# Modulation rows on column tiles, channel drives over three PSUM banks and channel outputs in four parts, in the first mixers of a two-block network

### Which function is being tuned?

```python
bu = jnp.einsum('lbgh,gph->lbgp', ul.astype(jnp.complex64), b_bar)
...
_, states = lax.associative_scan(_ssm_combine, (a, bu), axis=0)
y = jnp.real(jnp.einsum('lbgp,ghp->lbgh', states, c_c))
...
out = (jnp.einsum('bnkgqs,bnskd->bnqkgd', p_band, v_band)
       + jnp.einsum('bnkgqm,bmkd->bnqkgd', p_meta, v_meta))
...
mod_c = jax.nn.silu(c_ctx) @ w_ada[l][:, :n_mod * D_MODEL] + b_ada[l][:n_mod * D_MODEL]
...
mod = jax.nn.silu(c) @ w_ada[l] + b_ada[l]
```

### What was edited?

**Modulation.** The 16 matmuls of a group become four quads. Matmul q of a quad takes 32 columns of `cc` (of which the first two are its own; `cc` gets 30 zero columns at its end) and writes partitions 32q to 32q + 31 of acc0, so that four chunks of the 2048 rows are summed in four column tiles of the array. A quad waits for four ring slots and frees four. All groups use acc0. ACT copies all 128 partitions. In place of the way through memory, PE multiplies the copied row by a constant `fold` (one where the partition modulo 32 is 0 or 1), which sums the four tiles and transposes: four matmuls with 128 stationary and 2 moving columns, three steps into the next group. DVE adds `b_ada` two steps on, and the next group's first quad waits for that. The last group's fold is in the w_out stage. Three groups stand beside heads and states now, and nine beside the channels.

**Drives.** Each pair takes two of three banks (acc1 to acc3) in rotation; the cosine matmul waits for DVE's product two drives back, the sine matmul for the cosine product of the drive before. PE's drive j stands one step ahead of DVE's products of it. The block matrices are made by ACT (16 copies of 128x128 with the mask as scale), behind the angles.

**Outputs.** DVE multiplies the states in halves of four j. PE sums in four parts of four matmuls, in four successive steps, parts three and four beside the channel tile after next. The skip term is added two steps into it.

```diff
-            banks = [side] if g.name == "w_ada" else range(4 * side, 4 * side + 4) if g.tokens > T else range(2 * side, 2 * side + 2)
+            banks = [0] if g.name == "w_ada" else range(4 * side, 4 * side + 4) if g.tokens > T else range(2 * side, 2 * side + 2)
...
+def drive_banks(k, c, j):
+    d = 2 * (8 * c + j)
+    return k.acc[1 + d % 3][:, 0:L], k.acc[1 + (d + 1) % 3][:, 0:L]
...
-    for _ in range(5):
-        yield
-    pe.wait_ge(*s.at("ssm_u", c))
-    for j in range(8):
-        if c or j:
-            pe.wait_ge(*s.at("turned", c if j else c - 1, (j - 1) % 8))
-        pe.matmul(pair[0][:, 0:L], lb1[:, j, :], t_u, start=True, stop=True)
-        pe.matmul(pair[1][:, 0:L], lb2[:, j, :], t_u, start=True, stop=True).then_inc(*s.made("tensor_done", "driven", c, j))
-        yield
...
+    for step in range(16):
+        if step == 4:
+            pe.wait_ge(*s.at("ssm_u", c))
+            pe.wait_ge(*s.at("blocks", c))
+        if 4 <= step < 12:
+            j = step - 4
+            d, (cos, sin) = 8 * c + j, drive_banks(k, c, j)
+            if d >= 2:
+                pe.wait_ge(*s.at("turned", *divmod(d - 2, 8)))
+            pe.matmul(cos, lb1[:, j, :], t_u, start=True, stop=True).then_inc(*s.made("tensor_done", "driven_cos", c, j))
+            if d:
+                pe.wait_ge(*s.at("turned_cos", *divmod(d - 1, 8)))
+            pe.matmul(sin, lb2[:, j, :], t_u, start=True, stop=True).then_inc(*s.made("tensor_done", "driven", c, j))
+        if c >= 2 and step < 2:
+            channel_out(k, c - 2, 2 + step)
+        if step >= 14:
+            channel_out(k, c, step - 14)
+        yield
...
+def channel_out(k, c, part):
...
+    pe.wait_ge(*s.at("states", c, part // 2))
+    for j in (2 * part, 2 * part + 1):
         pe.matmul(out, k.lp1[:, P * j:P * j + P], cs[:, j, :], start=j == 0, stop=False)
         mm = pe.matmul(out, k.lp2[:, P * j:P * j + P], sn[:, j, :], start=False, stop=j == 7)
...
-    own(v.tensor_tensor(lb1, k.b1[:, c:c + 1, :].broadcast_to((P, 8, P)), mask, ALU.mult))
-    own(v.tensor_tensor(lb2, k.b2[:, c:c + 1, :].broadcast_to((P, 8, P)), mask, ALU.mult))
...
+    for half in range(2):
+        part = slice(4 * half, 4 * half + 4)
+        own(v.tensor_tensor(cs[:, part, :], cs[:, part, :], w[:, part, :], ALU.mult))
+        own(v.tensor_tensor(sn[:, part, :], sn[:, part, :], w[:, part, :], ALU.mult), "states", c, half)
+        yield
...
+    if c >= 2:
+        a.wait_ge(*s.at("driven", c - 2, 7))
+    for block, b in zip(k.drives[c % 2], (k.b1, k.b2)):
+        for j in range(8):
+            a.activation(block[:, j, :], b[:, c, :], ACT.Copy, scale=k.c("group_mask")[:, j:j + 1]).then_inc(*s.made("scalar_done"))
+    s.mark("scalar_done", "blocks", c)
...
+    for step in range(16):
+        if step == 3 and g.index:
+            modulation_fold(k, g.index - 1)
+        if step in (8, 10, 13, 15):
+            first = 4 * (8, 10, 13, 15).index(step)
+            if first == 0 and g.index:
+                pe.wait_ge(*s.at("modulation", g.index - 1))
+            for c in range(first, first + 4):
+                pe.wait_ge(*s.at("weights", g.ring[c]))
+            for q, c in enumerate(range(first, first + 4)):
+                mm = pe.matmul(g.out[0][32 * q:32 * q + 32, :], k.cc[:, 2 * c:2 * c + 32], k.slot(g.ring[c]), start=c < 4, stop=c >= KD - 4)
+            mm.then_inc(*s.made("tensor_done"))
...
+def modulation_fold(k, n):
+    pe, s = k.nc.tensor, k.s
+    pe.wait_ge(*s.at("drained", "w_ada", n))
+    out = k.acc[0] if n < ADA_ROWS - 1 else k.bank[3]
+    for m in range(4):
+        mm = pe.matmul(out[:, 2 * m:2 * m + 2], k.mods_row[:, P * m:P * m + P], k.c("fold"), start=True, stop=True)
+    mm.then_inc(*s.made("tensor_done", "folded", n))
...
-    a.activation(k.mods_row[0:2, :], g.out[0], ACT.Copy).then_inc(*s.made("scalar_done", "drained", g.name, g.index))
-    a.wait_ge(*s.now("scalar_done"))
-    a.dma_start(k.io["s_mods"][:, 512 * g.index:512 * g.index + 512], k.mods_row[0:2, :]).then_inc(
-        *s.landed("mods_out", "mods_out", g.index))
+        a.wait_ge(*s.at("folded", g.index - 1))
+    a.activation(k.mods_row[:, :], g.out[0], ACT.Copy).then_inc(*s.made("scalar_done", "drained", g.name, g.index))
...
-    beside(lockstep([heads(k), states(k)]), 19, groups[:5])
+    beside(lockstep([heads(k), states(k)]), 19, groups[:3])
     barrier(k, me, "heads")
...
-           72, groups[5:])
+           74, groups[3:])
```

More of the change, by code:

```diff
@@ L1177, in channels_tensor @@
+    if c >= 6:
+        for part in (2, 3):
+            channel_out(k, c, part)
+            yield
+def channel_out(k, c, part):
+    pe, s, out = k.nc.tensor, k.s, k.bank[3][:, 0:L]
+    w, cs, sn, t_u, tmp = k.turning[c % 2]
+    if part == 0 and c:
         pe.wait_ge(*s.at("ssm_y", c - 1))
-    pe.wait_ge(*s.at("states", c))
-    for j in range(8):
+    pe.wait_ge(*s.at("states", c, part // 2))
+    for j in (2 * part, 2 * part + 1):
         pe.matmul(out, k.lp1[:, P * j:P * j + P], cs[:, j, :], start=j == 0, stop=False)
```

103 lines of the change are left out of this document (49 added, 54 removed).

### What does the profiler show before the change?

One profiled execution on the slowest core, in us unless ns is written; L12 is line 12 of the kernel. 1 busy time (PEld: TensorE's weight loads), 2 busy tenths in 40 slices (PEclk: granted clock), 3 DMA queues, 4 the chain that ended last, 5 costly groups with the idle time before them and its releaser, 6 DMA issues.

```text
span 4327.2 us, 70988 instructions
## 1 busy us (share of the span) xinstructions
PE 4011.6 (93%) x28228; PEld 3563.3 (82%) x28228; DVE 2745.4 (63%) x5263; ACT 1819.6 (42%) x3379; POOL 137.1 (3%) x148
## 2 busy tenths in 40 slices
PE   8988889999999999999979989888798998999998
PEld 7534459999999888888878888888765998999998
DVE  5667666765666566648766676776744757656654
ACT  4244335554454422225433343343422545544544
POOL 0000000000000000000011111111000000000000
PEclk9999989999999999999999999999899999999999
DMA  6742235566666588856742222221632755656653
GB/s 188 235 125 77 68 90 160 168 195 194 193 195 217 154 261 256 255 156 209 213 121 58 67 72 60 69 60 51 185 98 86 241 164 146 194 194 193 195 195 133
DMA packets 383401, 669.51 MB, mean 155 GB/s; under 512 B 44098, under 2 KB 77635, under 8 KB 382685
## 3 DMA queue, kind: packets, MB, share of 16 engines
q1 hardware_dynamic: 329280, 597.83, 45.9%
q10 hardware_dynamic: 53788, 67.14, 4.7%
HBM read 634.84 MB, written 29.41 MB: 154 GB/s over the span
## 4 chain that ended last, share of the span: by engine, by line
PE 53%; DVE 9%; ACT 2%; issue 1%; ACTq 1%; POOL 0%; DMA 0%; DVEq 0%; POOLq 0%
PE acc L609 11%; PE acc L610 11%; PE acc L611 11%; PE acc L651 4%; PE bank L1967 2%; PE bank L1958 2%; PE bank L609 2%; PE bank L610 2%; PE bank L611 2%; PE bank L1965 1%; PE bank L2457 1%; PE acc L1763 1%; DVE weights_lo L584 1%; DVE level_masks L1620 0%; DVE arena L1797 0%
## 5 line engine op out<-in xcount | busy, mean ns | idle before, releaser
L584 DVE TENSOR_TENSOR weights_lo<-weights_ring,weights_hi 128x512 fp32r<-128x512 f32 x1760 | 1207.8, 690 | 973.2 <-ACT weights_hi L569 970.6
L569 ACT ACTIVATE weights_hi<-weights_ring 128x512 fp32r<-128x512 f32 x1760 | 1104.2, 630 | 1346.9 <-PE acc L611 1116.8
L610 PE MATMUL acc<-arena_halves,weights_hi 128*128 128x256 f32 (+2 forms) x3584 | 1037.2, 289 | 0.0
L609 PE MATMUL acc<-arena_halves,weights_lo 128*128 128x256 f32 (+1 forms) x3392 | 984.1, 290 | 23.1 <-DVE weights_lo L584 23.1
L611 PE MATMUL acc<-arena_halves,weights_hi 128*128 128x256 f32 (+1 forms) x3392 | 980.3, 289 | 0.0
L610 PE MATMUL acc<-moving_halves,weights_hi 128*128 128x256 f32 x3008 | 839.4, 279 | 0.0
L609 PE MATMUL acc<-moving_halves,weights_lo 128*128 128x256 f32 (+1 forms) x2816 | 789.7, 280 | 41.4 <-DVE weights_lo L584 41.0
L611 PE MATMUL acc<-moving_halves,weights_hi 128*128 128x256 f32 (+1 forms) x2816 | 785.8, 279 | 0.0
L610 PEld LDWEIGHTS acc<-arena_halves,weights_hi 128*128 128x128 f32 x3584 | 679.0, 189 | 15.1 <-issue 0.5
L609 PEld LDWEIGHTS acc<-arena_halves,weights_lo 128*128 128x128 f32 x3392 | 642.1, 189 | 41.3 <-DVE weights_lo L584 14.7
L611 PEld LDWEIGHTS acc<-arena_halves,weights_hi 128*128 128x128 f32 x3392 | 641.8, 189 | 14.8
(11 more groups left out here) (491 smaller groups left out, 5246.4 us busy)
## 6 DMA issues: line engine op xcount, KB each, us to landing
weights_ring<-in_w_in SPq DMA_DIRECT2D x624, 256.0 KB, 3.0
weights_ring<-in_w_ff SPq DMA_DIRECT2D x512, 256.0 KB, 3.0
weights_ring<-in_w_ada SPq DMA_DIRECT2D x384, 256.0 KB, 3.1
weights_ring<-in_w_up SPq DMA_DIRECT2D x256, 256.0 KB, 2.9
weights_ring<-in_w_down SPq DMA_DIRECT2D x256, 256.0 KB, 3.2
weights_ring<-in_w_out SPq DMA_DIRECT2D x128, 256.0 KB, 3.1
weights_ring<-in_w_branch SPq DMA_DIRECT2D x96, 256.0 KB, 3.3
s_state<-arena ACTq DMA_DIRECT2D x36, 256.0 KB, 3.3
```

Source lines behind the costliest of these rows:

```text
L569: a.activation(whi, k.slot(g.ring[kc]), ACT.Copy).then_inc(*s.made("scalar_done", "high", n))
L584: v.tensor_tensor(wlo, k.slot(g.ring[kc]), whi.bitcast(F32), ALU.subtract).then_inc(*s.made("vector_done", "low", n))
L609: pe.matmul(g.out[m], wlo[:, cols], xhi, start=first, stop=False, skip_group_check=g.shared)
L610: pe.matmul(g.out[m], whi[:, cols], xlo, start=False, stop=False, skip_group_check=g.shared)
```

### How fast was the old version?

| | us |
|---|---|
| median of three runs | 4357.66 |
| the three runs | 4357.66, 4361.27, 4327.44 |
| profiled execution | 4328.47 |
| its span | 4327.2 |
| first part of the mixers (heads, states) | 153 to 232 |
| second part (channels, attention) | 232 to 615.4 |

### What did the forecast say?

It took w_ada's matmuls on TensorE to end the first part, and TensorE and VectorE to take turns in the second, neither full. Second part -49, first -12, w_out +1 sum to -60: 4268.5, called 4270 us, range 4215 to 4335.

### What happened to the run time?

The kernel now needs 1.3% less time.

The changed kernel takes 4306.76 us (median of 9 runs, 4279.58 to 4311.35), the kernel before 4357.66 us (median of 9, 4327.44 to 4388.43). The ratio is 0.987, 95% interval 0.983 to 0.991: faster, by 1.3%. The forecast was 4270, its range 4215 to 4335.

What follows compares the result with a forecast made beforehand.

Steps and rivals of the forecast that it cites:

- (a): Second part, modulation matmuls: 36 quads of 2.5 us, 90 us in place of 116.8.
- (b): Second part: nine folds on TensorE at 1.5 us each, 14 us.
- (c): Second part: the rest of TensorE's work, drive pairs and output matmuls included, stays at 204 us.
- (d): Second part: TensorE's idle time falls from 62.6 to 25.6 us, as waits before drives and first output matmuls go.
- this rival: Quads: tiles all run side by side, 1.04 us a quad, VectorE's 286.5 us binds; 4226 us, chance 0.27.
- handed back in new waits: TensorE's queue: folds, quads and drives wait for other engines or loads, 50 of 60 us lost; 4318 us, chance 0.12.
- The clock rival: Second part: shorter modulation work lowers the granted clock; whole gain gone at 0.75; 4400 us at 0.63, chance 0.05.
- (e): Second part: VectorE loses 18 us of block products, is busy 249 us; the 18 us are hidden behind TensorE.
- (f): Second part: ScalarE gets 128 copies of 128x128, 32 us in all, costed at nothing.
- (g): First part: a new chain of addition, quads and loads ends it near 220 us, 12 us less.
- (h): w_out stage: a fold of 1.3 us replaces two transposes of 0.3 us on a full TensorE, 1 us more.

Runs made afterwards that it cites:

- quads on one tile: Changed kernel with all four matmuls of a quad going to the same column tile: 4359.85 us, first part 89.3, second part 396.3.
- channels alone: Kernel before with only the channels' half of the change, its old modulation matmuls all on acc0: 4323.22 us, second part 351.2.
- modulation alone: Kernel before with only the modulation half of the change (quads, folds, three and nine groups): 4352.71 us, second part 385.7.
- Two banks: Changed kernel with two drive banks (acc2, acc3) in place of three, still one step ahead: 4326.88 us, second part 359.2.
- attention first: Changed kernel with attention's strands ahead of the channels' in TensorE's order: 4271.93 us, second part 339.6.
- three undos: Changed kernel with, one at a time, two drive banks, outputs whole, or blocks on VectorE: 4326.88, 4305.58, 4276.76 us.
- folds apart: Changed kernel with the folds of the first two groups in acc1 and acc2: 4300.36 us, first part 60.8.
- the last kernel: Changed kernel with both folds of the first two groups in acc1 and acc2 and attention ahead in TensorE's order: median 4265.66 us, ratio to before 0.984.

### Why was the prediction right and where it was not?

The direction and the place held, and the second part's length. The terms under it did not, so that the length is in part luck. The sum (4268.5) lies 39 us under the profiled execution (4307.55): 15 of them arose in the mixers (-46 in place of -61), 24 outside them. By its steps, for the second part:

| term | forecast, us | measured, us |
|---|---|---|
| (a) quads | 90 | 45.1 |
| (b) folds | 14 | 12.9 |
| (c) rest of TensorE | 204 | 216.1 |
| (d) idle of TensorE | 25.6 | 70.3 |
| length | 334 | 344.4 |

(a) was mis-sized: a quad is 1.07 us at full clock, not 2.1. I had let a tile's second pass overlap only with the next tile's first; the trace has the first passes of all four within 0.03 us, and a quad only 0.04 to 0.05 us longer than one matmul. The Trainium skill, page TensorE: Matmul & The Clock Gate, section Measured speedup vs the span model, has a pack as long as one matmul plus some 4 ns a tile; from the 1.02 us of a matmul here that is an estimated 1.03, and the trace agrees to 0.04 us. The Trainium skill, the same page's section The mechanism (Part 3), speaks of the order of starts and ends and draws the tiles overlapping; that order would keep a tile waiting for a whole pass was my inference, and it is what failed. The quads on one tile show that this rival's mechanism was right. Its time (4226) was not, since it made VectorE the bound at 286.5 us, and the part is 344 long with VectorE idle for 95.

(d) is the step that failed. It left 25.6 us with 62.6 as the upper bound, and 70.3 were measured. "The 29.1 us before L1171 go" was true of that row and false of the sum: 56.2 us stand before the sine drive instead. I looked at what a bank waits for and not at what is queued behind the waiting instruction: with three banks the second matmul of a pair waits on a product that VectorE reaches after attention's turn, and attention's own matmuls are behind it. This is the case "handed back in new waits", in another place than its three. The runs of the halves split the miss. The channels alone leave TensorE idle for 44.2 us, 18 less than before where 37 were forecast. The modulation alone leaves it idle for 93.7, 31 more than before, where the sum had counted every microsecond of shorter matmuls as gained. Two banks show that the third bank still is worth some 15 us. What the queue behind the sine drive costs is less than its 56 us of waits suggest: attention first took 22 of them away and gained 5 to 8.

(c) is 12 us over, and the clock is enough for that (204 x 0.90 / 0.82 is 224). The clock rival came half true: 0.82 over the part, above its deciding 0.75. In all ten traces with quads side by side the second part has 0.77 to 0.85, in the four without 0.89 to 0.94 (before twice, channels only, one tile). What the low clock costs and what it would take to hold it, no run shows.

(e) held: 249 us, hidden, and taking it back cost nothing. So did (f): 128 copies are 38 us where 32 were taken, from 0.30 us start to start, and they delay nothing that shows.

```profile
L1277 ACT ACTIVATE arena<-arena,consts_sb 128x128 f32<-128x128 f32 x64 | 19.1, 390 | 0.0
```

The parts of the outputs were priced at 7.9 us in (d) and are worth 28, the most of the three undos. Cut to pieces, they let drives and attention through between them where the 8.16 us wait stood once a channel. That row was in hand, and times eight it is 65. It is VectorE's wait; the sum went by TensorE's idle time, in which I took only the waits before the outputs themselves.

(g) gave 7 of 12 us. The chain was the one forecast, addition, quads, loads, and from the addition to the end of the last quad it took 13.7 us where 13 were forecast. But the second addition came at 210.75, not 206, having waited for the fold. The quads in it took 1.94 us, at the lower clock. Rows of TensorE and VectorE in order of time:

```profile
208.85 1.86 PE L1317 MATMUL acc<-consts_sb,mods_row 128*128 128x2 f32 x8 [0.71 <-ACT mods_row L1327]
...
210.75 0.17 DVE L1341 TENSOR_TENSOR mods<-acc,params_sb 128x8 f32<-128x8 f32 x1 [4.75 <-PE acc L1317]
...
218.50 1.94 PE L1304 MATMUL acc<-weights_ring,cc 128*32 128x512 f32 x8 [2.09 <-DMA weights_ring<-in_w_ada]
222.47 1.93 PE L1304 MATMUL acc<-weights_ring,cc 128*32 128x512 f32 x8 [2.03 <-DMA weights_ring<-in_w_ada]
```

(h) was not measured by itself. From the mixers' end to the span's end the runs at the quicker pace (below) have 3707 to 3721 us, before 3712; 1 us can't be seen in that.

So the errors of (a) and (d) were of 45 us each and of opposite sign. The total of the part came out 10 us off, which is luck and says little for its terms. Of the signs named beforehand the length of the second part (325 to 345) and VectorE's waits for the cosine drive (10.5 us, the longest 1.9) came true. TensorE over 90% busy (it is 80%), 2.1 to 2.5 us a quad and the end of the first part by 224 (225.2) did not, and a quad near 0.9, named as a sign of being wrong, is what came.

### What carries over to other kernels?

Where two engines hand work to each other in lockstep, the gain of an extra buffer can't be read from the wait that goes (29 us here, 15 gained); look also at what is queued behind the next blocked instruction. Breaking up a long piece in an in-order queue (the 16 output matmuls, 28 us) was worth more here than the third bank. Time taken from an engine that already idles can return as idle time and as a lower clock (modulation only: nothing gained in the second part), so each half of a joined change should be tried alone. A result waiting in a bank that the next group needs can be given a bank of its own at no cost where one is free: 11 us here.

### What did the runs show of the hardware?

**Two paces of a full TensorE.** In the feed-forward stages TensorE is busy without a gap at granted clock 1.00, and yet does either 885 or 851 matmuls in 100 us, for a whole stage. A stretch of the second such stage in the changed kernel:

```profile
3700.00:3800.00 100.00, 100.00 (x851) 100.00 (x850) 57.97 (x99) 47.41 (x79) 0.00 (x0) 1.00 0.55 187
```

The same stretch of the kernel before:

```profile
3700.00:3800.00 100.00, 100.00 (x885) 100.00 (x884) 65.91 (x122) 51.44 (x90) 0.00 (x0) 1.00 0.64 195
```

The channels-only kernel had 852 in the first feed-forward stage, and so had the two-bank kernel; modulation only, folds apart and the last kernel were slow in the second, as the changed kernel was; the other traces in neither, those of five kernels with the change's quads among them. It costs about 25 us: from the mixers' end to the span's end it is 3736 to 3742 us in those runs (the changed kernel's profiled one too) and 3707 to 3721 in the others. It follows no edit here, and would explain why the times of a kernel fall into groups (the last kernel: 4260.63 to 4266.79 and 4290.77 to 4291.03). What sets it is open; no run varied anything that is likely to.

**Quads and the clock.** Four column tiles of two-pass f32 matmuls take 1.07 us at full clock (one matmul 1.02), 1.93 to 1.94 at the lower one, 3.62 at full clock when they share a tile.

**A change of form.** At full clock a pass of 512 columns is followed by the next of its own form after 0.43 us. Between a 32-column pass and a full-width one the step is 0.52 us, some 0.09 more. The 2-column matmuls of the kernel before have the same 0.52 to the full-width ones behind them, so the quads brought no new cost of this kind.
